# A decoder layer with routed experts: the dense ring's raw slots kept as the second expert-weight buffer and as one buffer of token rows

### What does this kernel compute?

```python
D_MODEL, SEQ, N_GROUPS, EXPERTS_PER_GROUP, D_EXPERT = 1024, 512, 4, 4, 512

def mem_cross_attn(h, mem, gq, gkv, wq, wkv, wo):
...
    o = jnp.einsum('bhqm,bmhd->bqhd', p, v).reshape(bsz, seq, MEM_HEADS * MEM_HEAD_DIM)
    return o @ wo

def hier_moe(h, rg, rgb, re, reb, wg, wu, wd):
    n = h.reshape(bsz * seq, d)
    gp = jax.nn.softmax((n @ rg + rgb).astype(jnp.float32), axis=-1)
    g_w, g_i = lax.top_k(gp, 1)
...
    e_p, e_i = lax.top_k(ep, TOP_K_IN_GROUP)
...
    for e in range(N_EXPERTS):
        he = jax.nn.silu(n @ wg[e]) * (n @ wu[e])
        out = out + combine[:, e:e + 1] * (he @ wd[e])
    return out.reshape(bsz, seq, d)
...
        x = x + mem_cross_attn(x, mem, norm_memq[l], norm_memkv[l], wq_mem[l], wkv_mem[l], wo_mem[l])
        hn = rms_norm(x, norm_ffn[l])
        x = x + hier_moe(hn, ...)
```

### What was edited?

`raw` is allocated outside the ring and lives on. Its slots 0 to 3 (2 MB) become the second of the five weight buffers, in place of one allocated in the experts' block; slot 4 becomes one of the two buffers of gathered token rows. The transfer of the second weight (up of expert 0) is issued in the output projection's block, after the last dense unit has been split. The experts' block loads the third weight where it loaded the second, and the fourth and fifth after the stores of the token rows. Everything else is as it was.

```diff
--- before.py
+++ after.py
@@ -187,9 +187,9 @@
         token_f = d.sb("token_f", [P, TT])
         zero_i = d.sb("zero_i", [P, NE * T // P], I32)
 
+        raw = d.sb("raw", [P, RAWS, KT, P])
         ring = ExitStack()
         g_ = Area(ring)
-        raw = g_.sb("raw", [P, RAWS, KT, P])
         w_hi = g_.sb("w_hi", [P, RING, KT, P], F32R)
         w_lo = g_.sb("w_lo", [P, RING, KT, P], F32R)
         raw_in = [nc.alloc_semaphore(f"raw_in{n}") for n in range(RAWS)]
@@ -1141,7 +1141,7 @@
             ORDER += [("gate", e), ("up", e), ("down", e - 1)]
         ORDER += [("gate", NE - 1), ("down", NE - 2), ("up", NE - 1), ("down", NE - 1)]
         TILE0 = {what: 4 * m for m, what in enumerate(ORDER)}
-        pieces = [rkv[:, 0:8, :].rearrange("p k t -> p (k t)")]
+        pieces = [rkv[:, 0:8, :].rearrange("p k t -> p (k t)"), raw[:, 0:4, :, :].rearrange("p n k c -> p (n k c)")]
         ways_hi = [br_hi[:, 2 * n:2 * n + 2, :].rearrange("p k t -> p (k t)") for n in range(4)]
         ways_lo = [br_lo[:, 2 * n:2 * n + 2, :].rearrange("p k t -> p (k t)") for n in range(4)]
         piece_in = [nc.alloc_semaphore(f"piece_in{n}") for n in range(PIECES)]
@@ -1257,6 +1257,8 @@
                 sp.wait_ge(S["o_mm"], 2 * MH)
                 sp.dma_start(g_row, norm_ffn[0:1, :].to_broadcast([P, D])).then_inc(S["g_in"], 16)
                 sp.wait_ge(S["rb_in"], 32)
+                sp.wait_ge(split_lo, len(UNITS))
+                load_piece(sp, 1)
 
             @block.tensor
             def _(pe):
@@ -1616,7 +1618,7 @@
         most_i = moe.sb("most_i", [P, 1], I32)
         experts = ExitStack()
         weights = Area(experts)
-        pieces += [weights.sb(f"piece{n}", [P, PIECE])[:, :] for n in range(PIECES - 2)]
+        pieces += [weights.sb(f"piece{n}", [P, PIECE])[:, :] for n in range(PIECES - 3)]
         pieces.append(rkv[:, 16:24, :].rearrange("p k t -> p (k t)"))
         ways_hi += [weights.sb(f"way_hi{n}", [P, 1024], F32R)[:, :] for n in range(4, WAYS)]
         ways_lo += [weights.sb(f"way_lo{n}", [P, 1024], F32R)[:, :] for n in range(4, WAYS)]
@@ -1641,7 +1643,7 @@
             most = a.sb("most", [P, 1])
             small_root = t16[:, 0, 0:1 + TT]
             picks = [a.sb(f"picks{e}", [P, TT, SLOTS]) for e in range(2)]
-            xg = [a.sb(f"xg{u}", [P, D]) for u in range(2)]
+            xg = [raw[:, 4, :, :].rearrange("p k c -> p (k c)"), a.sb("xg1", [P, D])]
             x_hi = [a.sb(f"x_hi{u}", [P, KT, SLOTS], F32R) for u in range(2)]
             x_lo = [a.sb(f"x_lo{u}", [P, KT, SLOTS], F32R) for u in range(2)]
             silu = a.sb("silu", [P, DE])
@@ -1689,12 +1691,12 @@
             @block.sync
             def _(sp):
                 sp.dma_start(tok_scr.rearrange("(p n) a -> p (n a)", p=P), zero_i[:, :]).then_inc(S["zeroed"], 16)
-                load_piece(sp, 1)
+                load_piece(sp, 2)
                 sp.dma_start(y_scr[NO_ROW:NO_ROW + 1, :].rearrange("a (p n) -> (a p) n", p=16), zero_i[0:16, :].bitcast(F32)).then_inc(S["no_row"], 16)
                 for i in range(TT):
                     sp.wait_ge(S["hn_n"], i + 1)
                     sp.dma_start(hn_scr[i * P:(i + 1) * P, :], hn_tok[:, i, :]).then_inc(S["hn_out"], 16)
-                for n in range(2, PIECES):
+                for n in range(3, PIECES):
                     load_piece(sp, n)
                 sp.wait_ge(S["scattered"], 16 * 2 * TT)
                 sp.dma_start(toks[:, :], tok_scr[0:SLOTS * NE, :].rearrange("(s e) a -> s (e a)", e=NE)).then_inc(S["toks_in"], 16)
```

### What did one profiled run look like?

One profiled execution on the slowest core, in us unless ns is written; L12 is line 12 of the kernel. 1 busy time (PEld: TensorE's weight loads), 2 busy tenths in 40 slices (PEclk: granted clock), 3 DMA queues, 4 the chain that ended last, 5 costly groups with the idle time before them and its releaser, 6 DMA issues. The chain is left out here.

```text
span 1211.9 us, 19494 instructions
## 1 busy us (share of the span) xinstructions
PE 1149.1 (95%) x7926; PEld 915.1 (76%) x7926; DVE 773.8 (64%) x1182; ACT 607.1 (50%) x919; POOL 75.6 (6%) x135
## 2 busy tenths in 40 slices
PE   6999999999989999998999999999698999999995
PEld 6986777777867777775778888768577887888873
DVE  2126576574847667675775454433567899989985
ACT  5227666663232333233543332244557778778874
POOL 1000000000021111120000000000031000000001
PEclk9999999999999999999999999999799999999998
DMA  9574556568974555453744532300399999999985
GB/s 290 142 228 122 164 175 202 163 180 243 259 215 111 121 123 139 122 151 110 299 148 164 160 87 87 122 18 2 128 255 379 399 398 398 400 396 399 399 329 196
DMA packets 239901, 255.28 MB, mean 211 GB/s; under 512 B 52360, under 2 KB 178466, under 8 KB 237954
## 3 DMA queue, kind: packets, MB, share of 16 engines
q1 hardware_dynamic: 233044, 235.08, 59.3%
q0 software_dynamic: 5760, 14.17, 3.5%
q10 hardware_dynamic: 1005, 4.76, 1.6%
HBM read 212.52 MB, written 41.46 MB: 210 GB/s over the span
## 5 line engine op out<-in xcount | busy, mean ns | idle before, releaser
L242 PE MATMUL bank<-xn_hi,w_hi 128*128 128x512 f32 (+1 forms) x664 | 278.2, 419 | 2.8 <-DVE conv_y L970 1.8
L244 PE MATMUL bank<-xn_hi,w_lo 128*128 128x512 f32 (+1 forms) x664 | 261.6, 394 | 0.0
L243 PE MATMUL bank<-xn_lo,w_hi 128*128 128x512 f32 (+1 forms) x664 | 260.1, 392 | 0.0
L237 DVE TENSOR_TENSOR w_lo<-raw,w_hi 128x1024 fp32r<-128x1024 f32 x106 | 129.8, 1225 | 154.0 <-ACT w_hi L225 153.5
L225 ACT ACTIVATE w_hi<-raw 128x1024 fp32r<-128x1024 f32 x106 | 111.5, 1052 | 107.1 <-PE bank L244 99.7
L242 PEld LDWEIGHTS bank<-xn_hi,w_hi 128*128 128x128 f32 (+1 forms) x664 | 124.9, 188 | 38.0 <-issue 6.6
L243 PEld LDWEIGHTS bank<-xn_lo,w_hi 128*128 128x128 f32 (+1 forms) x664 | 125.2, 189 | 30.4 <-issue 5.7
L244 PEld LDWEIGHTS bank<-xn_hi,w_lo 128*128 128x128 f32 (+1 forms) x664 | 124.9, 188 | 28.7
L1170 DVE TENSOR_TENSOR xn_lo<-piece,xn_hi 128x1024 fp32r<-128x1024 f32 x76 | 88.9, 1219 | 10.4 <-ACT xn_hi L1165 10.2
L1165 ACT ACTIVATE xn_hi<-piece 128x1024 fp32r<-128x1024 f32 x76 | 75.7, 1056 | 29.0 <-DMA piece<-in_w_e_up 14.9
L1786 PE MATMUL bank<-xn_hi,x_hi 128*128 128x512 f32 x188 | 76.2, 405 | 7.0 <-DVE xn_lo L1170 7.0
(11 more groups left out here) (375 smaller groups left out, 1965.4 us busy)
## 6 DMA issues: line engine op xcount, KB each, us to landing
raw<-in_w_in SPq DMA_DIRECT2D x66, 512.0 KB, 4.2
piece<-in_w_e_up SPq DMA_DIRECT2D x11, 2048.0 KB, 23.0
piece<-in_w_e_gate SPq DMA_DIRECT2D x9, 2048.0 KB, 18.8
piece<-in_w_e_down SPq DMA_DIRECT2D x9, 2048.0 KB, 20.9
rkv<-in_w_e_gate SPq DMA_DIRECT2D x7, 2048.0 KB, 19.2
rkv<-in_w_e_down SPq DMA_DIRECT2D x7, 2048.0 KB, 20.7
rkv<-in_w_e_up SPq DMA_DIRECT2D x5, 2048.0 KB, 23.8
raw<-in_wkv_mem SPq DMA_DIRECT2D x16, 512.0 KB, 4.5
```

Of the source, the lines that this page charges most:

```text
L237: ops.tensor_tensor(w_lo[:, u % RING, :, 0:wide], raw[:, n % RAWS, :, 0:wide], w_hi[:, u % RING, :, 0:wide].bitcast(F32), ALU.subtract).th ...
L242: nc.tensor.matmul(out[0:wide, :], w_hi[:, n, k, 0:wide], hi[:, k, :], start=first, stop=False)
L243: nc.tensor.matmul(out[0:wide, :], w_hi[:, n, k, 0:wide], lo[:, k, :], start=False, stop=False)
L244: return nc.tensor.matmul(out[0:wide, :], w_lo[:, n, k, 0:wide], hi[:, k, :], start=False, stop=end)
```

### How long did it take before?

| | us |
|---|---|
| median of 3 runs | 1214.77 (1212.85 to 1216.67) |
| the profiled execution | 1213.68 |
| its span in the profile | 1211.9 |
| TensorE busy | 1149.1 (95%) |
| VectorE busy | 773.8 (64%) |
| ScalarE busy | 607.1 (50%) |

### Did it help?

New time over old: 0.9956, so close to no change.

| | before | after |
|---|---|---|
| median, us | 1214.88 (6 runs, 1212.83 to 1216.67) | 1208.38 (6 runs, 1206.89 to 1209.68) |
| ratio after to before | | 0.9956 (95%: 0.9942 to 0.9970) |
| span of the profiled execution, us | 1211.9 | 1205.1 |

The change made the kernel 6.5 us faster by the medians (1214.88 - 1208.38); by the ratio it is 5.3 us, with an interval of 3.6 to 7.0 us. The forecast was 3.3 us, to 1211.5 us.

The account below looks back on a forecast made before the run. TensorE was taken as the bound; 2 to 3.6 us of wait plus up to 1 us of low clock were summed as 2.5 to 4 us, so 1214.8 - 3.3 = 1211.5 us, range 1207.5 to 1215.5.

Parts of the forecast that it names:

- the bound: Expert stage: TensorE sets the end, idling only 7.2 us before the last expert's end, at longest 3.6 us.
- The scatter: Between routing and experts: with 5.2 us less queued in front, token numbers land 2 to 4 us sooner, the sixth weight too.
- the other case of the forecast: At the scatter: if its landing is pure latency, nothing moves and time stays 1214.8 us; within 0.3% had chance 0.46.
- the queue's wait for the scatter: Experts' block: the sixth weight's issue at 906.28 us waited for the scatter of token numbers, not for a buffer.
- The two terms that were too small: Expert stage, TensorE: 2 to 3.6 us of the sixth weight's wait and up to 1 us of low clock.
- The wait: TensorE's longest wait, for the sixth weight, 3.6 us: 2 to 3.6 us of it would be saved.
- The low clock: TensorE near 918 us, after the sixth weight's wait, at granted clock 0.65: up to 1 us saved.
- an earlier split: The first weight's earlier split saves nothing, since TensorE is then busy with routing.
- The feared delay of the first gather by 4 us: Token rows: bunched reads meet stores and gathers, first gather 4 us late, 1219 us; slower by over 0.3% had chance 0.09.

### Why the kernel became faster, and by more than was forecast

**The main cause.** A 2 MB weight transfer was moved from a burst in which the DMA engines are full (376 and 381 GB/s from 870 to 880 and from 880 to 890 us) to a stretch in which they moved 1 to 2 GB/s. With this transfer alone put back, and the new buffers kept, the kernel took 1214.35 us, as before (ratio 0.9995, 0.9986 to 1.0005), against 1208.38 us with it early. In the trace the time comes back at one place: before gate of expert 2 TensorE had waited 3.6 us for the sixth weight and had then run eight steps at 0.42 us instead of 0.233 us, at 1.2 GHz. Both are gone, 5.1 of the 5.9 us that the experts' block became shorter; 0.5 us come from a shorter wait before expert 7.

**Where the change acts.** The forecast took TensorE for the bound, with 7.2 us of waits and the longest, 3.6 us, for the sixth weight. That was the right place. It left out the second bound. From about 910 us the weight stream keeps the DMA engines full at 398 GB/s until about 1170 us. From 1021.9 to 1130.6 us TensorE did six experts there without a wait, 18.1 us each. An expert needs three weights, one gather and one store, 3 x 2.10 + 2 x 0.52 = 7.34 MB, which by estimate takes 18.4 us at 398 GB/s and 18.1 us at the 405 GB/s of the changed kernel. So in the kernel before the stream falls back by about 0.3 us with every expert, and 2 MB transferred ahead of time (5.2 us of the stream) are a lead that lasts to the end. ScalarE, which splits each weight first, waited 54 us for weights in the kernel before (885 to 1190 us); those waits are hidden only as long as tiles are split ahead. With the sixth weight issued ahead of the scatter in the kernel before, the 3.6 us wait went away, yet 3.9 us were lost between 925 and 1020 us, and the kernel took 1213.14 us. With the change ScalarE waits 0.5 us for weights:

```profile
ACT xn_hi L1165 <- DMA raw<-in_w_e_up: 0.5, 1, 0.5
```

where the kernel before had, as its largest sums,

```profile
ACT xn_hi L1165 <- DMA rkv<-in_w_e_gate: 17.8, 6, 6.8
ACT xn_hi L1165 <- DMA piece<-in_w_e_up: 14.9, 9, 2.3
ACT xn_hi L1165 <- DMA piece<-in_w_e_gate: 11.7, 7, 2.6
ACT xn_hi L1165 <- DMA rkv<-in_w_e_up: 9.0, 5, 2.4
```

**The scatter.** The forecast was that with 5.2 us less in front of it the scatter of token numbers would land 2 to 4 us sooner, and the sixth weight with it. The direction was right and the size too small. The last scatter landed 4.7 us after its start instead of 11.2 us, and the whole scatter 6.6 us and the sixth weight 9.6 us sooner counted from the block's start. So the other case of the forecast, a landing that is pure latency, is out. That weight transfers in flight delay the scatter was shown apart: with the fifth weight taken from beside it in the kernel before, the last scatter landed in 5.57 us. The Trainium skill, in "DMA: Bandwidth & Descriptors", section "Queues, rings and completion order", says that a DMA's semaphore increment is a strongly ordered write, which lands only after every earlier write of that engine, across its queues. The trace is in line with this: the same eight scatters took 9.5 to 11.4 us beside the weights and 4.7 to 8.1 us with 2 MB less. It would also be in line with scatters and weights that merely share the engines; no run here tells the two apart.

**The issue of the sixth weight.** The forecast hung the whole gain on the queue's wait for the scatter. This step failed in part. With the second weight early but the sixth issued as late as before, 40 us into the block, the kernel still took 1209.34 us (ratio 0.9954): the sixth weight landed 11.5 us after its issue instead of 13.1 us, and the wait was 1.6 us with the granted clock at 1.00 behind it. And with the scatter over 5.7 us sooner, by holding back the fifth weight, but no transfer moved ahead of the block, the kernel took 1213.32 us. Bytes out of the burst are what count. What the earlier issue adds shows only in the traces, one execution each: the last transposes of gathered rows come 277.1 us after the block's start with it and 279.2 us without it.

**The two terms that were too small.** The wait was forecast at 2 to 3.6 us and gave all of its 3.6 us, the upper end, because the sixth weight came far sooner than needed. The low clock was forecast at up to 1 us and gave 1.5 us: it is either there or not. With the sixth weight held back a wait of 1.6 us left the clock at full speed, and in the kernel before the wait of 3.6 us was followed by 1.2 GHz. So the sum was 5.1 us rather than 3.3 us. The forecast's two terms add up to 2 to 4.6 us, not to the 2.5 to 4 us that it gave as their sum. Its range, 1207.5 to 1215.5 us, took in no gain at all as well, so it does not speak for the steps.

**What held.** The forecast expected nothing from an earlier split, because TensorE is then busy with routing. It named the first weight, but it is the second whose first tiles are split sooner, and that gave nothing: the block's first transposes of gathered rows come 25.6 us after its start after the change and 25.7 us before. The feared delay of the first gather by 4 us did not come: it lands 7.9 us after its issue instead of 7.6 us, the second gather 10.3 us instead of 8.2 us, and TensorE has no wait for token rows in either kernel.

### What carries over to other kernels?

When a burst of transfers stands between two compute stages, ask first whether a buffer of the earlier stage is already dead and can take one of them while the DMA engines are idle; reordering inside the burst gave 1.1 and 1.3 us by the medians in the old buffers and about 3 us in the new ones, moving 2 MB out of it gave 6.5 us by the medians and 5.3 us by the ratio. Price a TensorE wait with the clock that follows it. Look at the splitting engine's waits for DMA, not only at TensorE's, and divide the bytes of one expert by the stream's rate: they tell how close the weight stream is to being the next bound.

### What did the runs show of the hardware?

The stream's rate depended on where one of its five buffers starts. With the raw slots at an offset of 0 within 512 bytes, the changed kernel's stream ran at 405 GB/s from 1020 to 1140 us. With only these slots, which hold one of the five weight buffers and one of the two token-row buffers, moved to an offset of 192 bytes, it ran at 399 GB/s. The other four buffers kept their places. Over the same stretch the four kernels whose second weight buffer starts at 0 ran at 403 to 405 GB/s, and the four in which it starts at 192, the kernel before among them, at 398 or 399. The Trainium skill, in "DMA: Bandwidth & Descriptors", section "How a descriptor splits into AXI transactions", says that when a descriptor does not start at a multiple of 256 bytes, its first transaction starts at the boundary below, and the bytes before the start are fetched unused and still cost beats of the transfer. The two rates agree with it in direction, if it holds for the side that is written; whether this is the mechanism was not tried.

Whether the clock fell behind a wait of TensorE did not go by the wait's length alone. Behind the 2.1 us before gate of expert 1, which every kernel has, it stayed at 1.00; behind 1.6 us before expert 2 with the sixth weight held back it did too. But behind 1.93 us before expert 7, with the fifth weight behind the scatter, it was 0.50 from 1016 to 1018 us, as behind 3.6 us in the kernel before. So what a wait costs is read from the granted clock behind it.

One thing stays open. In the kernel before the sixth weight was issued at 906.3 us, but the engines moved only 51 and 71 GB/s in the two stretches of 2 us from 906 to 910 us, while the fifth weight's last part landed at 908.8 us. With nothing left over from before, the changed kernel reached 199 and 380 GB/s from 900 to 904 us, after an issue at 898.9. What held the engines in the first case was not measured.
